# Eight cores, one encoder layer: six more landing places for weight slabs, the sparse heads' preparation moved into the last value block, tanh in place of sigmoid, and no slab splitting on GpSimd in the last stage

## The diff under test

- **Raw slabs.** `SPARE` goes from 3 to 6 and now counts raw places, not split ones: in the last stage 5 + 6 raw places are filled in turn (`RAW_SLOT`), the six in the room of x^T (`x_home`). The split ring is 4 slabs everywhere, and `lead` is 3 everywhere. The first use of the six waits for the end of V7.
- **Blocks.** GB0 stands where QB0 stood (behind V5), QB0 stands between V6 and K7, and the last stage begins with QB1: `LATE_SLAB` goes from 121 to 129, and 75 slabs are left in the stage.
- **Sparse heads.** `kb_turn` 0 and 1 and `block_turn` of QB0 are made within V7 (behind its fourth, fifth and sixth step of 8), in the half of x^T that V7's first slab was the last to read (`x_half_free`); vb is split behind step 1 of QB1. Head 8 starts 3 steps behind V7 (8 before) and the heads follow every 45/7 steps.
- **tanh.** The sigmoid is computed as (1 + tanh(z/2))/2 with the halves folded into neighbouring operations.
- **GpSimd** splits no slab of the last stage.
- **First stage.** Only the last tile of keys multiplies the 8 columns of wi; the other seven have 320 columns. One small read of the bank is added (L1013 of the changed kernel).

```diff
-RAW, SPLIT, SPARE, LEAD = 5, 4, 3, 3
+RAW, SPLIT, SPARE, LEAD = 5, 4, 6, 3
...
-           "K4", "V4", "PG0", "PLE0", "K5", "V5", "QB0", "K6", "V6", "K7", "V7", "GB0", "QB1", "GB1",
+           "K4", "V4", "PG0", "PLE0", "K5", "V5", "GB0", "K6", "V6", "QB0", "K7", "V7", "QB1", "GB1",
...
-LATE_SLAB = FIRST_SLAB["GB0"]
+LATE_SLAB = FIRST_SLAB["QB1"]
+RAW_SLOT = [n % RAW for n in range(LATE_SLAB)]
+for _n in range(LATE_SLAB, N_SLABS):
+    _m = (_n - LATE_SLAB) % (RAW + SPARE)
+    RAW_SLOT.append((LATE_SLAB + _m) % RAW if _m < RAW else _m)
...
-B_PERIOD = 55, 8
+B_PERIOD = 45, 7
...
-                stages.append((end["V7"] + 3 if b == "QB0" else end[b] + (5 if b == "QB1" else 4), ("block_turn", b)))
+                stages.append((start["V7"] + 5 if b == "QB0" else end[b] + (7 if b == "QB1" else 4), ("block_turn", b)))
...
-    stages += [(e + 5, ("kb_turn", 0)), (e + 6, ("kb_turn", 1)), (e + 10, ("b_split", "v")), (e + 9, ("b_split", "y"))]
+    v7 = start["V7"]
+    stages += [(v7 + 3, ("kb_turn", 0)), (v7 + 4, ("kb_turn", 1)), (e + 1, ("b_split", "v")), (e + 9, ("b_split", "y"))]
     for i in range(H_B):
-        at = e + 8 + B_PERIOD[0] * i // B_PERIOD[1]
+        at = e + 3 + B_PERIOD[0] * i // B_PERIOD[1]
...
-FIRST_LATE_TURN = TURNS.index(("kb_turn", 0))
+FIRST_LATE_TURN = TURNS.index(("v_turn", H_A - 1, 0))
...
     if n >= LATE_SLAB:
-        return n % 6 == 2
+        return False
...
-            return min(n + 1 + LEAD + min(SPARE, max(0, n - LATE_SLAB) // 4), N_SLABS)
+            return min(n + 1 + LEAD, N_SLABS)
...
-                if n >= RAW:
+                if n >= LATE_SLAB + RAW + SPARE:
+                    wait_lo(sp, n - RAW - SPARE)
+                elif n >= LATE_SLAB + RAW:
+                    sp.wait_ge(proj_done, DONE_AT["V7"])
+                elif n >= RAW:
                     wait_lo(sp, n - RAW)
...
-                if b == "OA0" and s == (0, 0):
+                if b == "OB0" and s == (2, 0):
...
+                    w = FIRST_COLS if t == KEY_TILES - 1 else FIRST_COLS - H_IDX
...
-                    nc.scalar.activation(g2[:], g1[:], ACT.Sigmoid).then_inc(sig_ok, 1)
+                    nc.scalar.activation(g2[:], g1[:], ACT.Tanh, scale=0.5).then_inc(sig_ok, 1)
```

More of the change, by code:

```diff
@@ L103 @@
 N_SLABS = _n
-LATE_SLAB = FIRST_SLAB["GB0"]
+LATE_SLAB = FIRST_SLAB["QB1"]
[3 more added lines that the diff above has]
+    RAW_SLOT.append((LATE_SLAB + _m) % RAW if _m < RAW else _m)
+RAW_TURN = [RAW_SLOT[:n + 1].count(RAW_SLOT[n]) for n in range(N_SLABS)]
 RING = 4
@@ L114 @@
     _n = 2 if kind(_b) in "KV" else 1
-    _late = BLOCKS.index(_b) >= BLOCKS.index("GB0")
-    if _b == "GB0":
+    _late = BLOCKS.index(_b) >= BLOCKS.index("QB1")
+    if _b == "QB1":
         EARLY_READ, _ring = dict(_last), 0
@@ L299, in build_program @@
     X_COLS = KT * BAND
-    x_hi, x_lo = sb("x_hi", [P, X_COLS], F32R), sb("x_lo", [P, X_COLS], F32R)
+    with nc.sbuf_tensor("x_hi", [P, X_COLS], F32R) as x_hi, nc.sbuf_tensor("x_lo", [P, X_COLS], F32R) as x_lo:
+        pass
+    x_home = sb("x_home", [P, 2 * X_COLS])
     raw = sb("raw", [P, RAW, SLAB])
@@ L364, in build_program @@
     const_in, pos_in, p_in = sem("const_in"), sem("pos_in"), sem("p_in")
-    raw_in = [sem(f"raw_in{i}") for i in range(RAW)]
+    raw_in = [sem(f"raw_in{i}") for i in range(RAW + SPARE)]
     head_in, head_ok = sem("head_in"), sem("head_ok")
@@ L397, in early, with raw_of @@
         return hi_flat[:, at + a:at + b], lo_flat[:, at + a:at + b]
-    def slab_parts(n):
-        if n >= LATE_SLAB:
-            turn = (n - LATE_SLAB) % (SPLIT + SPARE)
-            if turn >= SPLIT:
-                at = slice(B_AT["slabs"] + (turn - SPLIT) * SLAB, B_AT["slabs"] + (turn - SPLIT + 1) * SLAB)
-                return x_hi[:, at], x_lo[:, at]
-            n = LATE_SLAB + turn
+    def raw_of(n):
+        slot = RAW_SLOT[n]
+        if slot < RAW:
+            return raw[:, slot, :]
+        at = (slot - RAW) % 2 * X_COLS + B_AT["slabs"] + (slot - RAW) // 2 * SLAB
+        return x_home[:, at:at + SLAB]
+    def slab_parts(n):
         slot = (FIRST_ITEMS - 1 - n) % SPLIT
@@ L535, in slab @@
                     src, w = io["w_slabs"][n - FIRST_ITEMS], SLAB
-                sp.dma_start(raw[:, n % RAW, 0:w], src).then_inc(raw_in[n % RAW], 16)
+                sp.dma_start(raw_of(n)[:, 0:w], src).then_inc(raw_in[RAW_SLOT[n]], 16)
             for n in range(N_SLABS):
@@ L586, in _ @@
                         for at, h, l in item_parts(done):
[L587 removed]
+                            nc.gpsimd.tensor_tensor(l, raw_of(done)[:, at], f(h), ALU.subtract).then_inc(pool_lo_ok, 1)
                     done += 1
@@ L645, in first @@
                         x = own(x_hi, k), own(x_lo, k)
-                    last = product3([(bank[t][:, 0:FIRST_COLS], *x, *first_weights(k), True, True)], k == 0, k == KT - 1)
+                    w = FIRST_COLS if t == KEY_TILES - 1 else FIRST_COLS - H_IDX
+                    last = product3([(bank[t][:, 0:w], *x, *(part[:, 0:w] for part in first_weights(k)), True, True)], k == 0, k == KT - 1)
                 last.then_inc(slab_used, 2)
@@ L807, in split_hi @@
                     return
-                act.wait_ge(raw_in[n % RAW], 16 * (n // RAW + 1))
+                act.wait_ge(raw_in[RAW_SLOT[n]], 16 * RAW_TURN[n])
                 wait_slot(act, n)
                 for at, h, _ in item_parts(n):
-                    last = nc.scalar.copy(h, raw[:, n % RAW, at])
+                    last = nc.scalar.copy(h, raw_of(n)[:, at])
                 last.then_inc(hi_ok, 1)
@@ L832, in _ @@
                         act.wait_ge(p_in, 16)
-                        nc.scalar.copy(pe_hi[:], p_raw).then_inc(pe_hi_ok, 1)
+                        nc.scalar.activation(pe_hi[:], p_raw, ACT.Copy, scale=0.5).then_inc(pe_hi_ok, 1)
                     if k - 1 in TABLE_AT:
@@ L959, in split_lo @@
                 for at, h, l in item_parts(n):
-                    last = nc.vector.tensor_tensor(l, raw[:, n % RAW, at], f(h), ALU.subtract)
+                    last = nc.vector.tensor_tensor(l, raw_of(n)[:, at], f(h), ALU.subtract)
                 last.then_inc(lo_ok, 1)
```

35 lines of the change are left out of this document (17 added, 18 removed).

## What the kernel has to compute

```python
proj = x @ w_in + b_in                          # x 1024 x 2048
qa, ka, va, ga, qb, kb, vb, gb, qi, ki, wi = split(proj)   # 4 x 1024, 1024, 128, 128, 1024, 512, 64, 8 columns
ya = chunk_relpos_attention(qa, ka, va, rel_bias)          # 8 heads, a band of 9 chunks of 64 keys
qb, kb, qi, ki = rope(...)
yb = indexed_sparse_attention(qb, kb, vb, qi, ki, wi, 256) # 8 heads share one key and value; the top 256 keys
y = concat([ya * silu(ga), yb * silu(gb)]) @ w_out
ple = sigmoid(x @ w_pg + b_pg) * (p @ w_ple)
out = layer_norm(2 ** 0.25 * x + y + ple, ln_g, ln_b)
```

## Where the time went without the edit

| | before |
|---|---|
| three runs, us | 614.38, 615.8, 630.76 |
| median, us | 615.8 |
| the profiled execution's own time, us | 614.14 |
| span of its slowest core (core 3), us | 612.3 |
| spans of the eight cores, us | 602.7 to 612.3 |
| mean granted TensorE clock, core 3 | 0.975 |
| busy, core 3: TensorE, VectorE, ScalarE, GpSimd, us | 564.5, 414.6, 295.4, 193.4 |
| moved by DMA, core 3 | 111.75 MB, mean 182 GB/s |

### One profiled run, no edit

One profiled execution on the slowest core, in us unless ns is written; L12 is line 12 of the kernel. 1 busy time (PEld: TensorE's weight loads), 2 busy tenths in 40 slices (PEclk: granted clock), 3 DMA queues, 4 the chain that ended last, 5 costly groups with the idle time before them and its releaser, 6 DMA issues.

```text
span 612.3 us, 8527 instructions; the slowest of 8 cores (602.7 to 612.3 us)
## 1 busy us (share of the span) xinstructions
PE 564.5 (92%) x3292; PEld 514.2 (84%) x3292; DVE 414.6 (68%) x586; ACT 295.4 (48%) x408; POOL 193.4 (32%) x115
## 2 busy tenths in 40 slices
PE   5999899878999999999999999999977998988992
PEld 5999899557999989989989989998756876876871
DVE  3785653876425775766758866574887878875785
ACT  4545124655522263362245352223776787774750
POOL 2000703436223156074063177230326211121311
PEclk9999999999999999999999999999996999997996
DMA  8769693887322248177186184123886898998851
GB/s 204 197 193 254 194 222 116 260 252 228 101 70 79 69 147 258 35 175 229 36 191 226 60 280 153 38 83 91 290 263 213 242 240 255 250 273 291 278 194 69
DMA packets 32441, 111.75 MB, mean 182 GB/s; under 512 B 3872, under 2 KB 6064, under 8 KB 32016
## 3 DMA queue, kind: packets, MB, share of 16 engines
q1 hardware_dynamic: 30096, 102.32, 53.8%
q0 software_dynamic: 2304, 8.88, 7.8%
HBM read 110.13 MB, written 1.05 MB: 182 GB/s over the span
## 4 chain that ended last, share of the span: by engine, by line
PE 67%; DVE 13%; DMA 10%; ACT 4%; issue 4%; POOL 1%; SPq 0%; ACTq 0%; DVEq 0%
PE banks L626 61%; DMA raw<-in_w_slabs 9%; DVE slab_lo L960 4%; PE banks L791 2%; PE banks L714 2%; ACT slab_hi L811 2%; DVE x_lo L960 2%; DMA raw<-in_x_t 1%; PE banks L792 1%; POOL slab_lo L587 1%; DVE prob_t L966 1%; ACT x_hi L811 1%; DVE score L1131 1%; DVE row L1246 0%; DVE row L1234 0%
## 5 line engine op out<-in xcount | busy, mean ns | idle before, releaser
L587 POOL TENSOR_TENSOR slab_lo<-raw,slab_hi 128x1024 fp32r<-128x1024 f32 x59 | 146.5, 2491 | 333.2 <-ACT slab_hi L811 332.8
L811 ACT CAST slab_hi<-raw 128x1024 fp32r<-128x1024 f32 (+2 forms) x168 | 156.2, 946 | 95.4 <-DMA raw<-in_w_slabs 44.5
L960 DVE TENSOR_TENSOR slab_lo<-raw,slab_hi 128x1024 fp32r<-128x1024 f32 (+2 forms) x109 | 129.4, 1196 | 45.4 <-ACT slab_hi L811 33.8
L626 PE MATMUL banks<-x_hi,slab_hi 128*128 128x384 f32 (+1 forms) x512 | 120.8, 312 | 1.8 <-DVE masks_band L994 1.8
L626 PE MATMUL banks<-x_hi,slab_lo 128*128 128x384 f32 (+1 forms) x512 | 119.3, 309 | 0.0
L626 PE MATMUL banks<-x_lo,slab_hi 128*128 128x384 f32 (+1 forms) x512 | 119.2, 309 | 0.0
L626 PE MATMUL banks<-slab_hi,x_hi 128*128 128x512 f32 (+1 forms) x286 | 110.7, 387 | 8.8 <-DVE slab_lo L960 3.7
L626 PE MATMUL banks<-slab_hi,x_lo 128*128 128x512 f32 (+1 forms) x286 | 106.8, 373 | 0.0
L626 PE MATMUL banks<-slab_lo,x_hi 128*128 128x512 f32 (+1 forms) x286 | 106.6, 373 | 0.0
L626 PEld LDWEIGHTS banks<-x_hi,slab_hi 128*128 128x128 f32 x512 | 79.8, 188 | 2.6 <-issue 2.1
L626 PEld LDWEIGHTS banks<-x_hi,slab_lo 128*128 128x128 f32 x512 | 79.3, 188 | 0.0
(11 more groups left out here) (184 smaller groups left out, 701.7 us busy)
## 6 DMA issues: line engine op xcount, KB each, us to landing
raw<-in_w_slabs SPq DMA_DIRECT2D x172, 512.0 KB, 5.2
raw<-in_x_t SPq DMA_DIRECT2D x15, 512.0 KB, 5.4
bias_row<-in_b_rows POOLq DMA_DIRECT2D x13, 256.0 KB, 7.4
raw<-in_w_first SPq DMA_DIRECT2D x16, 164.0 KB, 4.3
row<-in_x_own POOLq DMA_DIRECT2D x1, 1024.0 KB, 14.7
toeplitz<-in_toep POOLq DMA_DIRECT2D x8, 128.0 KB, 4.1
kv_b<-in_ln_g POOLq DMA_DIRECT2D x1, 1024.0 KB, 11.1
masks_band<-in_ln_b POOLq DMA_DIRECT2D x1, 1024.0 KB, 15.0
```

Of the source, the lines that this page charges most:

```text
L587: nc.gpsimd.tensor_tensor(l, raw[:, done % RAW, at], f(h), ALU.subtract).then_inc(pool_lo_ok, 1)
L626: last = nc.tensor.matmul(o, ll if p == 2 else lh, rl if p == 1 else rh, start=first and p == 0 and opens, stop=final and p == 2 and closes)
L811: last = nc.scalar.copy(h, raw[:, n % RAW, at])
L960: last = nc.vector.tensor_tensor(l, raw[:, n % RAW, at], f(h), ALU.subtract)
```

## A guess before measuring

TensorE bounds the middle; in the last stage late splits cost it 25.3 us. Span 612.3 - 25.3 + 9 + 2.3 + 1.0 - 1.3 = 598.0, with 1.8 around it 599.8, forecast 600 us; range 590 to 613.

## On the chip

Change in run time: -3.4%.

The changed kernel takes **593.5 us** (median of four executions, 592.56 to 594.82); the kernel before, with one more execution beside them, has a median of 616.9 us. In some executions one or two pairs of cores had a lower clock than the rest and the whole took longer, so the ratio leaves the slow executions out, and the table of the experiments further down goes by the mean span of all cores with a granted clock over 0.96. The ratio is 0.966, with an interval of 0.961 to 0.971: **faster, by 3.4%**. The direction and the range (590 to 613) hold; the time itself is that of rival A (591 to 595).

What follows compares the result with a forecast made beforehand.

Steps and rivals of the forecast that it cites:

- rival A: Last stage: full cover, only 0 to 4 us of TensorE's loss stays, 591 to 595 us in all; chance 0.16.
- 9 us left of 25.3: Last stage: of the 25.3 us TensorE lost beyond 153.1 us of work, 9 us would stay.
- bank wait: Start of last stage: QB1's first matmul waits until VectorE has read V7 out, +2.3 us, between 1.1 and 3.5.
- Three bounds this close: Last stage: TensorE's work 140.7 us, VectorE's 134, the DMA's end 146 to 150, so not all the loss goes.
- Rival B: Last stage: the three-slab lead is too short at half the heads; rest 17 to 22, 608 to 613 us; chance 0.18.
- C: Last stage: all eight heads stall by 1.8 us and the clock drops, 24.8 us on top, 625 us; chance 0.04.
- D: Last stage: added raw places stay unused, late slabs wait for VectorE; rest 13 to 16, 604 to 607 us; chance 0.12.
- DMA: Last stage: 39.8 MB at 273 to 280 GB/s take 142 to 146 us, ending with TensorE or before it.
- First stage: First stage: 336 matmuls go from 328 to 320 columns, -1.3 us, ends 0 and -3.7.
- Turns inside V7: Within V7: turns share one bank, each waiting for the previous one's copy and subtraction; +1.0 us, between 0 and 3.
- Moved block: Eight slabs (11.1 us) and three turns (1.3 us) leave the last stage and come back earlier; 0 in all.
- Tables: Last stage: ten table loads less, 12.8 us of ScalarE, whose busy time goes from 123.3 to about 100 us.

## Afterwards

### Why the prediction was right in its direction and 6.5 us too high

**The step that failed is "9 us left of 25.3".** By the prediction's count 140.7 of the stage's 145.4 us are work and 2.3 the bank wait, so the rest is 2.4 us. That term was 6.6 us too large. Everything else together went 1.6 us the other way: the part up to V7's end came at +13.6 where 12.1 was counted, and 0.1 lies behind the stage. The sum of 598.0 so becomes the measured 593.0. (The count of work is itself about 1.5 us too high, before and after alike, as a `pv` keeps TensorE for 1.9 us, 530.37 to 532.27 in the changed kernel's chain, and not for 2.07. In the mean of all cores the stage shrank by 31.9 us where 26.4 were counted, and the term was 5.5 us too large.)

The 9 was not worked out but picked between two rows: QI to GA, which would make 20, and the middle, which would make 1. The measured rest lies almost at the middle's end. The first row was not looked into. Its own rows, core 3 of the kernel before from 100 to 160 us, first a wait, then a group:

```profile
ACT slab_hi L811 <- DMA raw<-in_w_slabs: 10.7, 10, 2.8
...
L960 DVE TENSOR_TENSOR slab_lo<-raw,slab_hi 128x1024 fp32r<-128x1024 f32 x14 | 23.2, 1678 | 7.2 <-ACT slab_hi L811 6.8
```

ScalarE waits for slabs to land, and VectorE's splits take 1678 ns on average beside eleven of GpSimd, two conditions that the change removes from the last stage. The third that the prediction names, the tables, is not in this row: one load falls into it, at 155.75 us. The five-place run says the same from the other side: with lead 3 and five places ScalarE waits for transfers for 19.1 us, and 8.6 us are lost. What made the first row slow was thus for the most part the places and GpSimd, and not the lead. "Three bounds this close" did not add up to a loss either: VectorE, busy 131.5 of 145.4 us, kept TensorE's slab matmuls waiting for 0.9. That the forecast still landed in its range is the width of the range, which took in rival A.

**Rival A** (full cover, a rest of 0 to 4 us, 591 to 595) is what happened, on top of the bank wait; 0.16 was too little for it. It had the right ground for it (ScalarE at 100 us, measured 100.3), and the ground against it, VectorE at 134 of 145, turned out to be no ground at a lead of 3; in the tail, where VectorE is busy 16.3 of 17 us, it came near to one.

**Rival B** (short lead) does not occur at lead 3. At lead 2 it costs 4.9 us, not 8 to 13. **C** is excluded: it wanted 1.8 us at each of eight heads, and one head stalls, by 1.2 to 1.8 us on the eight cores, the others by about 0.5 or less. **D** (places unused) is refuted by 40 slabs through them and by 8.6 us without them. Its sign, that SyncE would wait for splits as long as before, did not show: 134.2 us before, 99.8 now, and 128.8 with five places. The sign has to be read over all splits, though; the earlier trace rows has only those of VectorE into `slab_lo`, 63.1 us, and against that alone the 99.8 would look like a longer wait. Nor is such a wait a loss by itself: SyncE still stands still for two thirds of the stage, because it has run ahead.

**DMA.** The bytes were right (275 GB/s over 145.4 us is 40.0 MB, 39.8 were counted), the rate was not. The 30 us from 520 on show 326 GB/s at a share of 0.97; by that the same bytes need some 122 us, so the DMA was not close to a bound. 273 to 280 GB/s came from rows of 520 to 550 us, which held the two broadcast loads of ln_g and ln_b. These alone do not explain it: core 3 of the kernel before also carried only 255 GB/s at a share of 0.97 from 485 to 500 us, without them. What lowered the rate before stays open. The Trainium skill, DMA: Bandwidth & Descriptors, section Where 436 GB/s comes from, gives about 358 GB/s as a core's share of the memory. The 326 measured here lies below that figure but nearer to it than to the 273 to 280 of the forecast. Of the signs, a DMA share above 0.9 did not come: 0.84 over the stage, 0.19 from 563 us on, when the last slabs have landed.

**First stage** (-1.3). The stage's matmuls took 58.17 us instead of 59.11, thus -0.94; but the next turn begins at 76.90 us, 76.59 before, and about 200 us into the kernel it is 1.1 us behind. The stage began 0.34 us later on this core. The next 36 matmuls took 7.05 us, where 36 such matmuls at full rate take 5.3 (12 in 1.76), as they began at the lower level behind an idle time of 1.80 us. Core 5, granted clock in the column before the DMA share:

```profile
70.00:74.00 4.00, 4.00 (x18) 4.00 (x19) 3.93 (x9) 0.00 (x0) 4.00 (x5) 0.57 0.69 229
```

Core 3 shows 1.00 from 68 to 77 us before and after, and its turn begins at 76.44 us in the changed kernel, 76.59 before. So on core 5 the gain was given back to the later start and to the clock, and half of the cores, before as after, have such a stretch; what the further 0.8 us up to 200 us are is not settled (a later DMA in the chain at 107 us, 6.61 instead of 5.43 us, is a candidate, not tried).

**Turns inside V7** (+1.0): 0. They are 2.20 us apart, which is enough. **Bank wait** (+2.3): 2.26 idle, with the split ahead of the readout as described; the first six matmuls behind it cost 1.0 us more at the lower clock, which was not in the sum. The kernels that avoid it gain 0.3 to 1.9 us, less than both together, as a smaller wait follows. **Moved block** (0 in all, 12.4 leaving and coming back): the way to V7's end grew by 13.6 us from core 3 to core 5, of which 12.4 is this and 1.1 was there before 225 us, and by 11.4 in the mean of all cores. **Tables**: ScalarE 123.3 to 100.3 us, about 100 foreseen. In the earlier trace rows the load ends at 449.90 us and the sigmoid starts at 449.91. The Trainium skill, ScalarE: Activation LUTs, section What ACT_TABLE_LOAD costs, adds a drain of about 1380 ns to each switch; these rows have no room for it, and the rows decide. **VectorE**: 131.5, 134 foreseen. **Clock**: 0.99, 0.97 or more foreseen. **ln_g**: issued directly behind the last bias row, without an idle TensorE, as foreseen; with seven places an idle time of 3.38 us followed it.

**Chances.** 603.5 as the bound between faster and same had 0.61 on the right side. It would have been more if the middle's row had been followed. What the changed profile would show came out but for the stage's length (150 to 155 us forecast, 145.4 measured) and the DMA share.

### What to carry to other kernels

When several causes make the same queue late, take them away together and measure them singly only by undoing them: alone, tanh and the freed VectorE brought 2.0 and 2.7 us, undone they cost 4.6 and at least 5.2. For what will be left, go by the stretch that already runs under the coming conditions (here the middle of the kernel, whose loss scaled to the stage is 1 us), and ask of each other row which of its conditions the change removes. Before an idle engine is given another's work, look at what stands ahead of that work in its queue: one split behind a rotation cost TensorE 7.20 us. And when a wait before is compared with one after, take all names that it goes by: half of SyncE's waits stood under other tiles and another engine.
